# Seven Strassen-type products of a hybrid decoder layer: another order, sums kept in PSUM, four gate places, earlier operand loads

## The chip, the cores and the metric

The kernel runs on 1 core of one Trainium2 chip, as one launch. The metric is the device time of one execution in microseconds. The median of 3 runs before the change is 1610.53 us (1609.35 to 1610.55).

## The reference, cut to what matters

One decoder layer over 1024 tokens of width 1024, in float32, whose output must be met to float32-like accuracy. It has two branches that run over the same normalised input, and a merge:

```python
y_mla = mla_branch(...) * silu(gate_mla)                    # 1024 x 1024
y_ret = retention_branch(...) * silu(gate_ret)              # 1024 x 2048
merged = (sigmoid(merge_mla) * (y_mla @ w_proj_mla)
          + sigmoid(merge_ret) * (y_ret @ w_proj_ret))      # w_proj_ret: 2048 x 1024
x = x + gate * (merged @ w_out)
return rmsnorm(x, g_final)
```

The change is about `y_ret @ w_proj_ret`, the product of a 1024 x 2048 by a 2048 x 1024 matrix, and about what stands just before and behind it.

## The kernel before, in words

Each engine has its own instruction stream, written out by hand as one Python function per stage and engine; semaphores join them, and every engine works strictly in the order of its stream. So does SP, which issues almost all transfers of the last stages: a wait in SP's stream holds up each transfer written behind it.

A product in float32 is made of three TensorE matmuls on rounded halves: high times high, high times low, low times high. For every operand tile ScalarE (ACT) rounds the raw tile to its high part (`split_weight` and `high_t`), and VectorE (DVE) subtracts that from the raw tile for the low part (`lower_weight`, L615, and `low_t`, L1696).

The retention runs in 32 steps n (4 heads of 8 chunks of 128 tokens; `scalar_retention`, `vector_retention`, `tensor_retention`, `sync_retention`). At the end of each, DVE writes a gated output tile `y_ret` and SP stores it to HBM (`y_quads`). GpSimd (POOL) forms sums of token halves and head halves (`first_sums`, `other_sum`), which SP stores as `t_sums`. TensorE fills its gaps in these steps with the MLA branch's projection (L2550).

Then comes `y_ret @ w_proj_ret` as one level of the Winograd form of Strassen's method: 7 products (`RET_PRODUCTS`) in place of 8, P0 to P6 here. Each has 4 units (`QUADS`), a unit u is 24 matmuls of 128x512 into one PSUM bank (`ret_products`). The moving operand of a product is one of seven token-by-feature blocks, 2 MB in four groups of 512 KB (`load_t_operand`, L1091, into `t_raw`; then `t_hi`, `t_lo`); two products' operands have a place at a time. Group g is needed at the matmuls 6g to 6g+5 of a product's first unit. The weights are blocks of w_proj_ret or sums of blocks. POOL makes the sums (L1289, L1291, L1295), partly of a second loaded block (`load_second`), and SP loads the raw blocks ahead through a ring of three places (`load_weight`).

`RAW_BLOCK` and `t_source` give each product's operands. `GATED` names the products at whose end a quadrant of the output is complete. `ret_outputs` on DVE adds what belongs together, and `add_gated` multiplies the block by its gate and adds it to the merged tile in SBUF (two instructions). The gates come through `load_ret_t` into two places, in turn. P0's and P1's sums are copied to SBUF by ACT (`first_out`, `fifth_out`, L1717).

Two smaller streams run beside it: the row `gate` of the reference, made of 8 blocks by DVE (`weigh_gate`, L2246) and turned by four matmuls at unit `GATE_ROW_UNIT`; and w_out, loaded by `load_out_weight` and split at the units in `OUT_SPLIT`. The last stage, `tensor_output`, multiplies the merged tiles by w_out.

The order around the change: ACT and DVE treat, behind each unit u, first the outputs of u, then the weight of unit u+3, then the groups of the next product's operand (`GROUPS_SPLIT`: groups 0 and 1 behind a product's first unit, 2 behind its second, 3 behind its third), then the gate row, the merged tiles and w_out. SP issues an operand's groups in the iteration of a product's second unit (`quad == 1`), and the first operand's at the end of the retention (n = 31), behind the load of a stored half sum:

```python
pe.wait_ge(self.t_lo_ready, T_FROM + T_GROUPS * product + g + 1)   # TensorE, first unit of a product
if quad == 1 and 1 <= product < RET_PRODUCTS - 1: ...               # SP, operand of product + 1
sp.wait_ge(self.t_sum_stored, HALF_FROM + 16 * (k // 2))            # SP, load_first_half
```

Of the kernel before, what the change touches and what calls it, by code (L numbers as in the profile page):

```python
# [17 lines left out]
ALU = mybir.AluOpType  # L18
# [3 lines left out]
P = 128  # L22
# [76 lines left out]
RAW_BLOCK = (A11, A21, A12, A11, A12, A11, A22)  # L99
SECOND_BLOCK = {1: A22, 5: A21}  # L100
SUMMED = (1, 3, 4, 5)
KEPT_SUM = (1, 3, 4)
RET_UNITS = RET_PRODUCTS * QUADS
EVEN_BANKS, ODD_BANKS = (6, 7, 5, 3), (1, 2, 4, 0)
GATED = (2, 4, 5, 6)
# [3 lines left out]
SECOND_SUMS_FROM, THIRD_FROM, C_FULL_FROM = 11, 4, KD  # L109
# [7 lines left out]
OUT_BANKS = [(6, 7), (5, 3), (1, 2), (4, 0)]  # L117
# [25 lines left out]
class Layer:  # L143
# [3 lines left out]
    def __init__(self, nc, sem, a, t, d, out, pools):  # L147
# [85 lines left out]
        self.merge_t = z("merge_t", 72, [P, 2, HALF])  # L233
        merged_at = [Z + 76 * KB, Z + 80 * KB, Z + 84 * KB, H_HI_AT, H_LO_AT, Z + 96 * KB, H_HI_AT + 4 * KB, H_LO_AT + 4 * KB]
# [12 lines left out]
        for slot in range(2):  # L247
# [9 lines left out]
        self.third_out = z("third_sums", 32, [P, QUADS, HALF])  # L257
# [4 lines left out]
        out_at = [(Z + 64 * KB, Z + 68 * KB), (Z, Z + 4 * KB), (Z + 56 * KB, Z + 60 * KB)] \  # L262
            + [(H_HI_AT + (16 + 4 * n) * KB, H_LO_AT + (16 + 4 * n) * KB) for n in range(4)] + [(RING_AT, RING_AT + 4 * KB)]
# [42 lines left out]
    def semaphores(self, sem):  # L306
# [14 lines left out]
        self.x_late = sem("x_t_late_ready_then_first_and_sixth_products_summed")  # L321
# [93 lines left out]
        self.t_sum_stored = self.v_up_stored[2]  # L415

# [9 lines left out]
        self.second_sums = self.x_late  # L426
        self.third_sums = self.rot_added
# [4 lines left out]
        self.t_loaded = [sem("merge_t_even_loaded"), sem("merge_t_odd_loaded")]  # L432
        self.merge_summed = sem("merge_summed")
# [322 lines left out]
    def ret_bank(self, u):  # L756

        product, quad = divmod(u, QUADS)
        return (ODD_BANKS if product in (1, 4, 6) else EVEN_BANKS)[quad]

    def ret_block(self, tensor, gated):

        product, quad = divmod(gated, QUADS)
        tile, odd = 2 * quad + product // 2, (0, 1, 1, 0)[product]
        return tensor(tile).rearrange("p (a e n) -> p a e n", e=2, n=P)[:, :, odd, :]

    def t_source(self, product):

        quads, sums = self.d["y_quads"], self.d["t_sums"]
        return (quads[0, 0], sums[0], quads[1, 0], sums[1], quads[1, 1], sums[2], sums[3])[product]  # L770
# [236 lines left out]
    def sync_retention(self, sp):  # L1007
        d = self.d
        units = 0
        for n in range(CHUNK_STEPS):  # L1010
# [32 lines left out]
            if n + 3 < CHUNK_STEPS:  # L1043
                self.load_gate_chunk(sp, n + 3)

# [5 lines left out]
    def store_first_sums(self, sp, k):  # L1051
# [3 lines left out]
        if odd_head:  # L1055
# [4 lines left out]
            .then_inc(self.t_sum_stored, 16)  # L1060
# [6 lines left out]
    def load_first_half(self, sp, k):  # L1067
# [4 lines left out]
        sp.wait_ge(self.t_sum_stored, HALF_FROM + 16 * (k // 2))  # L1072
# [12 lines left out]
    def load_t_operand(self, sp, product, g):  # L1085
# [3 lines left out]
        else:  # L1089
            sp.wait_ge(self.ret_summed, QUADS * (product - 1))  # L1090
        sp.dma_start(self.t_raw[4 * (product % 2) + g][:, :, :],  # L1091
# [27 lines left out]
    def load_ret_t(self, sp, gated):  # L1119

        unit = 2 * KD + gated
        sp.wait_ge(self.merge_added, unit - 1)
        tile = (lambda n: self.d["act_t"][H_MLA + GATES + KD + n])
        sp.dma_start(self.merge_t[:, unit % 2, :].rearrange("p (a n) -> p a n", n=P), self.ret_block(tile, gated))\
            .then_inc(self.t_loaded[unit % 2], 16)
# [4 lines left out]
    def sync_output(self, sp):  # L1130
        a, d = self.a, self.d
        self.load_other_half(sp, CHUNK_STEPS - 1)
        self.load_weight(sp, R_RET + RING)
        self.store_first_sums(sp, CHUNK_STEPS - 1)
# [3 lines left out]
        sp.wait_ge(self.t_sum_stored, HALF_FROM + 16 * CHUNK_STEPS // 2)  # L1138
        for g in range(T_GROUPS):
            self.load_t_operand(sp, 1, g)  # L1140
        for u in range(1, RET_UNITS):
            self.load_weight(sp, R_RET + u + RING + 1)
            self.load_second(sp, u + RING + 1)
            if u == 2:
# [3 lines left out]
            product, quad = divmod(u, QUADS)  # L1148
            if quad == 1 and 1 <= product < RET_PRODUCTS - 1:
                if product == 1:  # L1150
                    for h in range(2):
                        for n in range(4):
                            sp.wait_ge(self.yr_stored[h][n], YR_FROM + 16 * 4)
                    for done, before in zip(self.half_stored, HALF_STORED_FROM):
                        sp.wait_ge(done, before + 16 * CHUNK_STEPS // 4)
                for g in range(T_GROUPS):
                    self.load_t_operand(sp, product + 1, g)
# [8 lines left out]
            if u == QUADS * 5:  # L1166
                sp.wait_ge(self.gate_step, KD)
# [1786 lines left out]
```

## Time and profile before

| | |
|---|---|
| median of 3 runs | 1610.53 us |
| the profiled execution's own time | 1610.54 us |
| its span, first to last instruction | 1608.7 us |
| TensorE busy in the span | 1548.3 us (96%) |
| VectorE, ScalarE, GpSimd busy | 994.2, 663.6, 398.7 us |
| mean granted TensorE clock | 0.992 |
| last MLA matmul starts, retention's end | 1333.15 us |
| first matmul of P0 | 1338.50 us |
| first matmul by w_out | 1514.64 us |
| last matmul starts | 1601.46 us |

Times within the span are us from its start. A matmul's row shows when it ran with its pipeline, so that rows overlap; the spacing of starts is the rate. "Idle before" is the time that the engine stood still in front of an instruction, and the arrow names what ended it.

### The profile page before, as it was taken

The numbers are of one execution on the slowest core, as the hardware profiler recorded it, in microseconds if no ns is written. First come the engines' busy times: TensorE is split into PE (matmuls) and PEld (weight loads), VectorE is DVE, ScalarE is ACT, GpSimd is POOL, SyncE is SP. The second block draws the span as 40 slices with busy tenths as digits, with TensorE's granted clock in tenths as the row PEclk, the third lists the DMA queues.
The fourth block names the chain that finished last, engine by engine and source line by source line (L and its number), as shares of the span: only waits on it lengthen the run. The fifth ranks groups of instructions, "written<-read, shape, count | busy, mean of one in ns | idle before, by whom it ended". The sixth has DMA issues, their size and how long they took to land. (4 is left out here: it accounts for less than half of the span.)

```text
span 1608.7 us, 20420 instructions
## 1 busy us (share of the span) xinstructions
PE 1548.3 (96%) x7472; PEld 1290.5 (80%) x7472; DVE 994.2 (62%) x1641; ACT 663.6 (41%) x1136; POOL 398.7 (25%) x318
## 2 busy tenths in 40 slices
PE   5999999999999999999999999999899998988998
PEld 4788888888888888788888888887687886867786
DVE  6884444444444467642666666669887875688844
ACT  7553455543333353432343433335444444424311
POOL 0033322322223201100000000027678663241000
PEclk9999999999999999999999999999999999999999
DMA  9333233322333334899265554558989879766432
GB/s 381 106 131 111 106 111 117 120 105 108 109 112 111 97 90 157 354 400 327 81 217 170 184 195 159 176 181 299 290 274 312 253 250 334 279 207 238 169 105 79
DMA packets 180355, 305.85 MB, mean 190 GB/s; under 512 B 12304, under 2 KB 117904, under 8 KB 171552
## 3 DMA queue, kind: packets, MB, share of 16 engines
q1 hardware_dynamic: 163536, 272.09, 49.4%
q10 hardware_dynamic: 12080, 15.60, 2.9%
q0 software_dynamic: 4640, 16.84, 2.6%
q8 instruction: 60, 0.98, 0.3%
q14 instruction: 39, 0.32, 0.1%
HBM read 200.42 MB, written 103.02 MB: 189 GB/s over the span
## 5 line engine op out<-in xcount | busy, mean ns | idle before, releaser
L1921 DVE TENSOR_TENSOR w_form<-w_pair,w_form 128x512 fp32r<-128x512 f32 x150 | 116.2, 776 | 124.9 <-ACT w_form L1505 123.3
L1505 ACT ACTIVATE w_form<-w_pair 128x512 fp32r<-128x512 f32 x150 | 94.7, 632 | 216.8 <-PE p_banks L2479 211.8
L1587 ACT ACTIVATE prob<-p_banks,neg_max 128x128 f32<-128x128 f32 (+3 forms) x64 | 47.5, 741 | 183.1 <-DVE neg_max L2048 183.1
L2476 PE MATMUL p_banks<-h_hi,w_form 128*128 128x512 f32 x300 | 116.9, 390 | 0.0
L2479 PE MATMUL p_banks<-h_hi,w_form 128*128 128x512 f32 x300 | 116.8, 390 | 0.0
L2478 PE MATMUL p_banks<-h_lo,w_form 128*128 128x512 f32 x300 | 116.8, 389 | 0.0
L1322 POOL DMA_DIRECT2D v_ret<-v_stage x32 | 17.5, 548 | 399.7 <-DVE v_stage L2025 399.4
L2758 PE MATMUL p_banks<-t_hi,w_hi 128*128 128x512 f32 x224 | 91.1, 407 | 19.1 <-DVE t_lo L1696 17.0
L1223 POOL TENSOR_TENSOR w_pair<-w_pair 128x512 f32<-128x512 f32 x25 | 32.5, 1299 | 235.4 <-DVE w_form L1921 235.4
L2760 PE MATMUL p_banks<-t_lo,w_hi 128*128 128x512 f32 x224 | 89.9, 401 | 0.0
L2761 PE MATMUL p_banks<-t_hi,w_lo 128*128 128x512 f32 x224 | 89.5, 400 | 0.0
L615 DVE TENSOR_TENSOR w_lo<-w_raw,w_hi 128x1024 fp32r<-128x1024 f32 (+3 forms) x63 | 70.3, 1119 | 28.7 <-ACT w_hi L594 28.2
L2518 PE MATMUL p_banks<-w_hi,h_hi 128*128 128x512 f32 x192 | 78.6, 409 | 0.6 <-DVE w_lo L615 0.6
L2478 PE MATMUL p_banks<-h_forms,w_form 128*128 128x512 f32 x200 | 77.9, 390 | 0.0
L2479 PE MATMUL p_banks<-h_sum_hi,w_form 128*128 128x512 f32 x200 | 77.9, 390 | 0.0
L2479 PE MATMUL p_banks<-h_forms,w_form 128*128 128x512 f32 x200 | 77.9, 390 | 0.0
L2476 PE MATMUL p_banks<-h_forms,w_form 128*128 128x512 f32 x200 | 77.9, 390 | 0.0
L2478 PE MATMUL p_banks<-h_sum_lo,w_form 128*128 128x512 f32 x200 | 77.9, 390 | 0.0
L2476 PE MATMUL p_banks<-h_sum_hi,w_form 128*128 128x512 f32 x200 | 77.9, 389 | 0.0
L2518 PE MATMUL p_banks<-w_lo,h_hi 128*128 128x512 f32 x192 | 76.5, 398 | 0.0
L2518 PE MATMUL p_banks<-w_hi,h_lo 128*128 128x512 f32 x192 | 76.3, 397 | 0.0
L594 ACT ACTIVATE w_hi<-w_raw 128x1024 fp32r<-128x1024 f32 (+3 forms) x63 | 53.0, 845 | 49.5 <-PE p_banks L2393 13.0
(350 smaller groups left out, 4459.6 us busy)
## 6 DMA issues: line engine op xcount, KB each, us to landing
w_pair<-in_w_pairs SPq DMA_DIRECT2D x25, 1024.0 KB, 4.8
v_ret<-v_stage POOLq DMA_DIRECT2D x32, 512.0 KB, 3.3
v_chunk<-v_ret SPq DMA_DIRECT2D x32, 512.0 KB, 4.5
w_raw<-in_w_ret SPq DMA_DIRECT2D x28, 512.0 KB, 4.6
w_raw<-in_w_dense SPq DMA_DIRECT2D x23, 512.0 KB, 5.3
act_t<-stage SPq DMA_DIRECT2D x40, 256.0 KB, 2.0
act_t<-stage_late SPq DMA_DIRECT2D x40, 256.0 KB, 2.0
ada<-in_w_ada SPq DMA_DIRECT2D x4, 2048.0 KB, 24.9
```

Source lines behind the costliest of these rows:

```text
L594: self.nc.scalar.activation(self.hi_place(r), self.split_source(r), ACT.Copy).then_inc(self.w_hi_ready, 1)
L615: self.nc.vector.tensor_tensor(self.lo_place(r), self.split_source(r), self.hi_place(r).bitcast(F32), ALU.subtract)\
L1505: self.nc.scalar.activation(self.form[f % FORM_SLOTS][:, 0, :], self.form_source(f), ACT.Copy).then_inc(self.form_hi, 1)
L1587: nc.scalar.activation(self.prob[:, g % 2, 0:width], p[:, 6:8, :].rearrange("p a n -> p (a n)")[:, 0:width], ACT.Exp, bias=self.neg_max[:, ...
L1921: nc.vector.tensor_tensor(self.form[f % FORM_SLOTS][:, 1, :], self.form_source(f), self.form[f % FORM_SLOTS][:, 0, :].bitcast(F32), ALU.su ...
L2476: self.nc.tensor.matmul(out, w_hi[:, cut], x_hi[:, q, :], start=fresh and q == 0, stop=False, skip_group_check=True)
L2478: self.nc.tensor.matmul(out, w_hi[:, cut], x_lo[:, q, :], start=False, stop=False, skip_group_check=True)
L2479: last = self.nc.tensor.matmul(out, w_lo[:, cut], x_hi[:, q, :], start=False, stop=q == KD // 2 - 1, skip_group_check=True)
L2518: ins = self.nc.tensor.matmul(self.p[:, FILL_BANKS[unit % 3], :], h[:, k, tok], w[:, cut], start=(k == 0 and kind == 0), stop=(k == KD - 1 ...
L2758: self.nc.tensor.matmul(out, self.w_hi[:, slot, cut], x_hi, start=fresh and k == 0, stop=False, skip_group_check=True)
L2760: self.nc.tensor.matmul(out, self.w_hi[:, slot, cut], x_lo, start=False, stop=False, skip_group_check=True)
L2761: last = self.nc.tensor.matmul(out, self.w_lo[:, slot, cut], x_hi, start=False, stop=k == KD - 1, skip_group_check=True)
```

## The change

The order of the products. With A11, A12, A21, A22 the four blocks of w_proj_ret:

| | before: weight, operand, what becomes of the sum | after |
|---|---|---|
| P0 | A11, quads[0,0]; ACT copies it | the same |
| P1 | A21+A22, sums[0]; ACT copies it | the same |
| P2 | A12, quads[1,0], added in PSUM onto P0; gated | A21+A22-A11, sums[1], added in PSUM onto P0; ACT copies it (`second_out`) |
| P3 | A21+A22-A11, sums[1]; DVE adds P0's copy | A12-(A21+A22-A11), quads[1,1], added in PSUM onto P1; DVE adds `second_out`; gated |
| P4 | A12-(A21+A22-A11), quads[1,1], added in PSUM onto P1; DVE adds `first_out`; gated | A12, quads[1,0], fresh; DVE adds P0's copy; gated |
| P5 | A11-A21, sums[2]; DVE adds two copies; gated | A11-A21, sums[2], added in PSUM onto P0+P2; DVE adds P1's copy; gated |
| P6 | A22, sums[3]; DVE subtracts it; gated | A22, sums[3] with its sign turned, added in PSUM onto P0+P2+P5; gated |

The operand's groups of product p+1 are issued in the iteration of p's first unit, and no longer behind a wait for every store; each product waits for its own. Its first operand is issued behind the stores of n = 29 and n = 30, and ACT and DVE split two groups at the end of step 30 and two at the end of step 31; three groups of P1's operand are issued in step 31. Gates have four places, the latter two on the place of the gate row's weights; w_out's blocks have other places and units. Stores of the odd heads' first sums count on a semaphore of their own, so that `load_first_half` waits for the even head's alone.

```diff
-RAW_BLOCK = (A11, A21, A12, A11, A12, A11, A22)
+RAW_BLOCK = (A11, A21, A11, A12, A12, A11, A22)
-GATED = (2, 4, 5, 6)
+GATED = (3, 4, 5, 6)
+T_PLACES = 4
-GATE_ROW_AT, GATE_ROW_UNIT = 4, 22
-OUT_SPLIT = {21: (0,), 25: (1, 2), 26: (3, 4), 27: (5, 6, 7)}
+GATE_ROW_AT, GATE_ROW_UNIT = 4, 24
+OUT_SPLIT = {18: (0,), 23: (1,), 25: (2, 3), 26: (4, 5), 27: (6, 7)}
+T_LOAD = {29: (0, 1), 30: (2, 3)}
+T_SPLIT = {30: (0, 1), 31: (2, 3)}
...
@@ sync_retention
             if n == CHUNK_STEPS - 1:
-                for slot in (0, 2):
-                    sp.wait_ge(*self.yr_stored_by(24 + 4 + slot - 8))
-                for g in range(T_GROUPS):
-                    self.load_t_operand(sp, 0, g)
+                for g in range(T_GROUPS - 1):
+                    self.load_t_operand(sp, 1, g)
...
+            for g in T_LOAD.get(n, ()):
+                self.load_t_operand(sp, 0, g)
...
@@ load_first_half
-        sp.wait_ge(self.t_sum_stored, HALF_FROM + 16 * (k // 2))
+        sp.wait_ge(*self.first_sums_stored(k // NT * NT - 1))
...
@@ load_ret_t
+        place = gated % T_PLACES
+        if gated >= T_PLACES:
+            sp.wait_ge(self.merge_added, 2 * KD + gated - T_PLACES + 1)
+        elif gated >= 2:
+            sp.wait_ge(self.gate_step, KD)
+        else:
+            sp.wait_ge(self.merge_added, 2 * KD - 1 + gated)
...
@@ sync_output
+            product, quad = divmod(u, QUADS)
+            if quad == 0 and 1 <= product < RET_PRODUCTS - 1:
+                for g in range(T_GROUPS):
+                    self.load_t_operand(sp, product + 1, g)
-            if quad == 1 and 1 <= product < RET_PRODUCTS - 1:
-                if product == 1:
-                    for h in range(2):
-                        for n in range(4):
-                            sp.wait_ge(self.yr_stored[h][n], YR_FROM + 16 * 4)
...
-            gated = self.gated_unit(u - 2) if u >= 2 else None
-            if gated is not None and gated + 2 < 2 * KD:
-                self.load_ret_t(sp, gated + 2)
+            if u == 13:
+                for gated in range(2, T_PLACES):
+                    self.load_ret_t(sp, gated)
+            elif T_PLACES <= u - 11 < 2 * KD:
+                self.load_ret_t(sp, u - 11)
...
@@ ret_outputs
+        if product < 3:
+            return
...
+        if product < 5:
+            dve.wait_ge(self.copied, COPIED_FROM + (2 * QUADS if product == 3 else 0) + quad + 1)
+            nc.vector.tensor_tensor(bank, bank, second if product == 3 else first, ALU.add).then_inc(self.c_full, 1)
         elif product == 5:
+            nc.vector.tensor_tensor(fifth, bank, fifth, ALU.add).then_inc(self.c_full, 1)
+        if product < 6:
+            dve.wait_ge(self.c_full, C_FULL_FROM + self.gated_unit(u) + 1)
+        self.add_gated(dve, u, fifth if product == 5 else bank)
...
@@ vector_retention
+            for g in T_SPLIT.get(n, ()):
+                self.low_t(dve, 0, g)
-        for g in range(T_GROUPS):
-            self.low_t(dve, 0, g)
```

## Rows read from the trace of the kernel before

**Rows 1.** The page's first part: busy time, share of the span, instructions.
```profile
PE 1548.3 (96%) x7472; PEld 1290.5 (80%) x7472; DVE 994.2 (62%) x1641; ACT 663.6 (41%) x1136; POOL 398.7 (25%) x318
```

**Rows 2.** Busy time by stretch: the seven products, then the products by w_out.
```profile
core 0: us, PE busy (x) PEld busy (x) DVE busy (x) ACT busy (x) POOL busy (x), PEclk, DMA share, GB/s
1333.40:1514.90 181.50, 162.41 (x679) 131.34 (x679) 135.18 (x132) 71.83 (x79) 45.50 (x19) 0.95 0.74 257
1514.90:1601.90 87.00, 86.94 (x384) 71.72 (x382) 41.55 (x69) 17.06 (x42) 0.00 (x0) 1.00 0.29 97
```

**Rows 3.** Timeline of TensorE: start, duration, instruction, idle time before and its releaser.
```profile
1331.50 0.66 PE L2706 MATMUL p_banks<-ident,out_n 128*128 128x128 f32 x4 [0.68 <-ACT out_n L1666]
...
1338.50 0.77 PE L2758 MATMUL p_banks<-t_hi,w_hi 128*128 128x512 f32 x1 [4.96 <-DVE t_lo L1696]
...
1414.86 0.80 PE L2758 MATMUL p_banks<-t_hi,w_hi 128*128 128x512 f32 x1 [4.28 <-DVE t_lo L1696]
...
1440.23 0.51 PE L2758 MATMUL p_banks<-t_hi,w_hi 128*128 128x512 f32 x1 [1.74 <-DVE t_lo L1696]
...
1459.80 0.50 PE L2758 MATMUL p_banks<-t_hi,w_hi 128*128 128x512 f32 x1 [1.56 <-DVE w_lo L615]
...
1466.40 0.50 PE L2758 MATMUL p_banks<-t_hi,w_hi 128*128 128x512 f32 x1 [2.18 <-DVE t_lo L1696]
...
1485.93 0.50 PE L2758 MATMUL p_banks<-t_hi,w_hi 128*128 128x512 f32 x1 [0.56 <-DVE w_lo L615]
...
1493.91 0.80 PE L2758 MATMUL p_banks<-t_hi,w_hi 128*128 128x512 f32 x1 [3.61 <-DVE t_lo L1696]
1494.50 0.63 PE L2760 MATMUL p_banks<-t_lo,w_hi 128*128 128x512 f32 x1
...
1499.62 0.63 PE L2760 MATMUL p_banks<-t_lo,w_hi 128*128 128x512 f32 x1
```

**Rows 4.** Who waited for whom, 1333 to 1522: us in total, times, longest.
```profile
DVE t_lo L1696 <- ACT t_hi L1691: 26.3, 12, 4.7
...
ACT t_hi L1691 <- DMA t_raw<-t_sums: 19.9, 9, 6.1
ACT t_hi L1691 <- DMA t_raw<-y_quads: 17.3, 8, 6.0
PE p_banks L2758 <- DVE t_lo L1696: 17.0, 6, 5.0
...
DVE merge_t L2142 <- DMA merge_t<-act_t: 4.5, 1, 4.5
```

**Rows 5.** Timeline of SP's issues: the first operand, P3's and P6's.
```profile
1331.59 0.36 SPq L1073 DMA_DIRECT2D half_sum<-t_sums  x1
1332.06 1.98 SPq L1091 DMA_DIRECT2D t_raw<-y_quads  x4
...
1389.33 2.15 SPq L1091 DMA_DIRECT2D t_raw<-t_sums  x4
...
1471.84 2.11 SPq L1091 DMA_DIRECT2D t_raw<-t_sums  x4
```

**Rows 6.** The tile t_raw: from issue to landing of its 28 transfers.
```profile
DMA to landing us min/median/max: 3.8/7.2/9.1
```

**Rows 7.** Timeline of VectorE: retention's last step, and a pass of P3's operand.
```profile
1328.60 0.70 DVE L2179 BATCH_NORM_STATS2 stats<-p_banks 128x6 f32<-128x512 f32 x1 [2.74 <-PE p_banks L2683]
...
1411.45 3.36 DVE L1696 TENSOR_TENSOR t_lo<-t_raw,t_hi 128x1024 fp32r<-128x1024 f32 x1
```

**Rows 8.** Timeline of GpSimd: the sum that ran beside that pass.
```profile
1411.14 2.59 POOL L1295 TENSOR_TENSOR w_kept_sum<-w_kept_sum,w_raw 128x1024 f32<-128x1024 f32 x1 [4.17 <-DMA w_raw<-in_w_ret]
```

**Rows 9.** Groups by line, 1333 to 1522: busy us, mean ns of one, idle before.
```profile
L1762 DVE TENSOR_TENSOR m_lo<-merged,m_hi_even 128x1024 fp32r<-128x1024 f32 x4 | 4.9, 1218 | 0.0
L2128 DVE TENSOR_TENSOR fifth_products<-third_sums,fifth_products 128x512 f32<-128x512 f32 x4 | 2.8, 692 | 0.4
L1717 ACT ACTIVATE first_products<-p_banks 128x512 f32<-128x512 f32 x4 | 2.3, 578 | 0.0
```

More of the change, by code:

```diff
@@ L233, in __init__ @@
         self.merge_t = z("merge_t", 72, [P, 2, HALF])
+        late_t = z("merge_t_late", 64, [P, 2, HALF])
+        self.ret_t = [place[:, n, :] for place in (self.merge_t, late_t) for n in range(2)]
         merged_at = [Z + 76 * KB, Z + 80 * KB, Z + 84 * KB, H_HI_AT, H_LO_AT, Z + 96 * KB, H_HI_AT + 4 * KB, H_LO_AT + 4 * KB]
@@ L744, in other_sums, with first_sums_stored @@
         return sum(n // NT % 2 for n in range(1, k, 2))
+    def first_sums_stored(self, k):
+        odd_head = k // NT % 2
+        done = sum(n // NT % 2 == odd_head for n in range(1, k + 1, 2))
+        return (self.fourth_stored, FOURTH_FROM + 16 * done) if odd_head else (self.t_sum_stored, HALF_FROM + 16 * done)
     def yr_stored_by(self, n):
@@ L769, in t_source @@
         quads, sums = self.d["y_quads"], self.d["t_sums"]
-        return (quads[0, 0], sums[0], quads[1, 0], sums[1], quads[1, 1], sums[2], sums[3])[product]
+        return (quads[0, 0], sums[0], sums[1], quads[1, 1], quads[1, 0], sums[2], sums[3])[product]
     def m_hi_at(self, k, n):
@@ L1090, in load_t_operand @@
             sp.wait_ge(self.ret_summed, QUADS * (product - 1))
+        if g == 0:
+            if product in (0, 3, 4):
+                last = (CHUNK_STEPS - NT if product == 0 else CHUNK_STEPS) - (1 if product == 3 else 2)
+                for n in (last - 2, last):
+                    sp.wait_ge(*self.yr_stored_by(n))
+            elif product in (1, 6):
+                sp.wait_ge(*self.first_sums_stored(CHUNK_STEPS - 1 - (NT if product == 1 else 0)))
+            else:
+                half = 0 if product == 2 else 1
+                sp.wait_ge(self.half_stored[half], HALF_STORED_FROM[half] + 16 * CHUNK_STEPS // 4)
         sp.dma_start(self.t_raw[4 * (product % 2) + g][:, :, :],
@@ L1292, in gpsimd_output @@
                 else:
-                    pool.wait_ge(self.w_lo_ready, R_RET + QUADS * (1 if product == 3 else 3) + quad + 1)
-                    first, other = (kept, raw) if product == 3 else (raw, kept)
+                    pool.wait_ge(self.w_lo_ready, R_RET + QUADS * (product - 1) + quad + 1)
+                    first, other = (kept, raw) if product == 2 else (raw, kept)
                     ins = nc.gpsimd.tensor_tensor(kept, first, other, ALU.subtract)
@@ L1705, in scalar_output @@
         consts = self.t["consts"]
-        for g in range(T_GROUPS):
-            self.high_t(act, 0, g)
         self.split_weight(act, R_RET + RING - 1)
@@ L2266, in vector_output @@
                 dve.wait_ge(self.rows_loaded, 16)
-                for half, bank in enumerate(ODD_BANKS[2:]):
+                for half, bank in enumerate(OTHER_BANKS[2:]):
                     cut = slice(half * HALF, (half + 1) * HALF)
@@ L2731, in ret_products @@
         out = self.p[:, self.ret_bank(u), :]
-        fresh = product not in (2, 4)
+        fresh = product in (0, 1, 4)
         pe.wait_ge(self.w_lo_ready, R_RET + u + 1)
@@ L2769, in tensor_merge @@
                 pe.wait_ge(self.merge_step, 2 * QUADS)
-                for half, bank in enumerate(ODD_BANKS[2:]):
+                for half, bank in enumerate(OTHER_BANKS[2:]):
                     cut = slice(half * HALF, (half + 1) * HALF)
```

131 lines of the change are left out of this document (53 added, 78 removed).

## The prediction

> **What bounds the kernel now.** I read the page's busy shares first: TensorE is busy 96% of the span [rows 1], so only two things can shorten it: less TensorE work, or fewer of its pauses. The change removes no matmul (7 products of 4 units of 24, and 4 for the gate row, before and after), so I looked for pauses. The stretches show where they lie [rows 2]: the 384 matmuls by w_out take 87.00 us, 0.2266 us each, at a granted clock of 1.00, without a gap. The 676 matmuls of the seven products would take 676 x 0.2266 = 153.2 us at that rate, but their stretch is 181.5 us long at a clock of 0.95. So 28.3 us are lost there, and that is the most that the change can win.
>
> The timeline of TensorE gives the pauses [rows 3]: 4.96 us in front of P0, 4.28 in P3, 1.74 in P4, 1.56 and 2.18 in P5, 0.56 and 3.61 in P6, together 18.9 us. The other 9.4 us are slow matmuls: behind the longest pauses they start (1499.62 - 1494.50) / 12 = 0.427 us apart, the lower of the two clock levels, 1.2 GHz. Behind 1.56 us and 2.18 us the first row takes 0.50 us where it takes 0.80 behind 3.61 us; so a short pause costs little more than itself. Counting the slow starts with their pauses, the losses are about 7.7 us at P0, 6.3 in P3, 1.9 in P4, 4.2 in P5 and 7.6 in P6, 27.7 us in all; 0.6 us is spread out.
>
> The waits say why [rows 4]: TensorE waits 17.0 us for the low part of an operand, VectorE waits 26.3 us for its high part, and ScalarE waits 19.9 + 17.3 us for the operand's transfer. It is one chain, and its start is SP's issue [rows 5]: P0's operand is issued at 1332.06, just behind L1073, when the last retention matmuls run; P3's at 1389.33 and P6's at 1471.84, each one unit (24 x 0.2266 = 5.44 us) into the product before. A transfer lands 3.8 to 9.1 us after its issue, half of them after 7.2 [rows 6]. So groups 0 and 1, which ScalarE could take 5.44 us into a product, come at about 5.4 + 7 = 12.4. VectorE, which works in order, stands still meanwhile and is late for everything behind.
>
> **Part by part.** *P0's operand.* Two groups are issued behind the store of n = 29, about 11 us earlier than now, two behind that of n = 30, about 5 earlier. Even at 9.1 us to landing [rows 6], group 0 is split before TensorE leaves the retention. Group 3 is needed 18 matmuls, 4.1 us, into P0, so its two passes of 1.22 us [rows 9] behind step 31 fit. What is late next: the passes of groups 0 and 1 now stand in front of VectorE's statistics of step 31, which start at 1328.60 [rows 7], and TensorE already waits 0.68 us for their result at 1331.50 [rows 3]. If the passes start at 1326 and one is held by a POOL sum, they end near 1329. I put 0.7 us on this (bounds: 0, and 3.2 for a landing at 9.1 us); of the 7.7 us 7.0 go. The cover is gone if the landing passes 1327, and then each us costs one.
>
> *Earlier issue of the others.* The iteration of a product's first unit is reached by SP before that unit begins, and the wait for the product before then ends at its start. So the groups are issued 5.4 us earlier and land 4 to 9 us into a product; ScalarE wants the first at 5.44 + 1.06 for a weight, and stands still 0 to 2 us where it now stands 4 to 6. SP's wait for all stores becomes one per product, for stores that have landed a product earlier. The weights of the next unit but two are issued behind 2 MB of operand; they are wanted over 10 us later. Price 0, bounds 0 and 9.1 - 5.4 = 3.7 us at one product.
>
> *P1's operand.* Three groups are issued in step 31 ahead of the last store and the second blocks for P1's four POOL sums. I put 0.5 us on P1, which has no pause now; bounds 0 and one landing's spread, 9.1 - 3.8 = 5.3.
>
> *Four gate places.* VectorE's one wait of 4.5 us for a gate [rows 4] stands right before the 4.28 us pause in P3. A gate is now requested at least four blocks ahead, so the wait goes; with the earlier operand all 6.3 us of P3 go. Bounds: 6.3, and 1.8 less if the POOL sum of [rows 8] is still in the way.
>
> *Sums kept in PSUM.* VectorE makes 13 passes per quad for outputs now (2 in P2, 1 in P3, 3 in P4, 4 in P5, 3 in P6) and 11 after (3, 3, 3, 2 in P3 to P6): 8 passes of 0.69 us [rows 9], 5.5 us less in all. ScalarE makes 4 more copies of 0.58 us [rows 9], hidden: it is busy 71.8 of 181.5 us [rows 2]. TensorE accumulates on a bank that was copied a product earlier; a matmul that adds is not seen to cost more than one that starts a sum (P2's now, without a pause). Price on TensorE 0.
>
> *Is VectorE fast enough?* A unit of P4 needs three output passes, one for a weight, one for an operand group on average and one for the merged tile: 3 x 0.69 + 3 x 1.22 = 5.73 us against TensorE's 5.44. With one pass for w_out P4 asks 4 x 5.73 + 1.22 = 24.1 us, P5 with its half-size merged pass 4 x 5.20 + 1.22 = 22.0, P3 some 19.3, P6 less; a product is 21.8 us of TensorE. Group 3's low part, behind the third unit's outputs, has 5.44 + 4.08 = 9.5 us from that unit's end and 4.5 us of own work before it: 5.0 us of slack. P4 eats 1.8 of it, and POOL's sums the rest: beside a sum of 2.59 us [rows 8] a pass of 1.22 us took 3.36 [rows 7]. P4 has four such sums; at 1.5 us each, P5's group 3 comes about 1.3 late, and P6's about as late. With restarts I put 1.8 us on P5 and 1.8 on P6; bounds 0, and what they lose now, 4.2 and 7.6.
>
> *A rule on that row.* The Trainium skill (SBUF — State Buffer, "Who interferes with whom") says that a VectorE instruction with two SBUF inputs contends with a GpSimd instruction that reads SBUF, and that whichever comes second is blocked until the first is done. The 3.36 us of [rows 7] agree with it. By that rule each of P4's four sums could hold VectorE for its whole length rather than my 1.5 us, and that is the second rival.
>
> *The tail.* w_out's blocks 2 to 5 come at P6's start, 6 and 7 behind the gate row; the last two are split behind unit 27 and wanted 6 x 12 x 0.2266 = 16.3 us into the next stage. Price 0; bounds 0 and 3.6, the longest pause that a late split makes in P6 now [rows 3].
>
> *Sum.* The profiled execution took 1610.54 us, its span 1608.7 and 1.8 around it; the median of the runs is 1610.53, so the sum holds for both. Recovered: 28.3 less what stays, 0.7 + 0.5 + 1.8 + 1.8 = 4.8, is 23.5 us. 1610.5 - 23.5 = **1587.0 us**.
>
> **The rivals.** *VectorE becomes the bound in P4 to P6.* For it: 24.1 us asked in 21.8, and POOL's sums on top. Against it: it stood still 26.3 us in this stretch, which its work now may use. P5 and P6 would keep their 4.2 + 7.6 us, with P0 and P1 as forecast: 28.3 - 11.8 - 1.2 = 15.3 recovered, 1595.2 us.
>
> *The issue is not earlier.* SP waits in order for the gate row's step and for gate places; if these hold it into the second unit, the loads start when they do now, and P3 to P6 keep 20.0 us. Only P0's 7.0 and a little go: about 1603.5 us. Against it: SP's iterations run a unit ahead.
>
> *Slower: the queue is crowded before P1.* P1 needs 2 MB of operand, 2 MB of weights and 2 MB of second blocks, 6 MB, which is 23 us at the stretch's 257 GB/s [rows 2], as much as P0 lasts. With three operand groups ahead, each POOL sum may wait for its second block, and the place for the next is freed only by that sum, so that the delay repeats. At 9.1 us for each of four units it costs 36.4 us, and 1610.5 - 24.0 + 36.4 = 1623 us (24.0: the gain without my term for P1). It decides for slower from 24.0 / 4 = 6.0 us per unit. Against it: today the same bytes come in one product later and P1 never pauses.
>
> *Nothing to see:* the pauses won return in other places.
>
> **How the numbers follow.** The forecast has 0.60, VectorE as the bound 0.20, no earlier issue 0.08, crowding 0.07, nothing 0.05. This kernel's runs tell a difference of 0.2% (3.2 us) from none. The first three are faster by more: 0.88; the same 0.05; slower 0.07. The forecast's own range is 1583 to 1592; with VectorE as the bound added, and its price open upwards by the 4.8 us of terms that I put on P0 to P6, the range is 1582.5 (all 28 us) to 1600. That leaves out 0.20.
>
> **What would show it.** Right: P0's first matmul less than 2 us behind the last MLA matmul; no pause over 3 us and a clock of 0.98 or more in the products; ScalarE's wait for t_raw's transfers well under half of 37 us; no gate wait. Pauses at the fourth group in P5 and P6, with a blocked pass before them, are the terms that I kept. Wrong: pauses in P1 released by a weight's low part (crowding), a wait of ScalarE for t_raw as long as now (issue not earlier), or a pause over 2 us in front of the last transposes of the retention (the split moved there).

## The result, and the profile after

The changed kernel takes 1590.89 us, the median of 4 runs (1589.84 to 1592.50); the kernel before took 1610.54 beside it (4 runs, 1609.35 to 1613.73). The ratio is 0.9876 (0.9859 to 0.9893): 19.6 us faster, 3.9 us above the forecast of 1587.0 and inside its range. The profiled execution took 1592.50 us, 18.0 less than the one of before.

The page, and busy time by stretch (products, w_out), answer to [rows 1, 2]:

```profile
PE 1542.7 (97%) x7472; PEld 1286.7 (81%) x7472; DVE 1003.9 (63%) x1633; ACT 665.6 (42%) x1140; POOL 400.3 (25%) x318
```
```profile
core 0: us, PE busy (x) PEld busy (x) DVE busy (x) ACT busy (x) POOL busy (x), PEclk, DMA share, GB/s
1333.84:1496.60 162.76, 156.34 (x678) 127.57 (x676) 140.32 (x125) 71.30 (x81) 47.26 (x19) 0.99 0.79 275
1496.60:1583.60 87.00, 87.00 (x385) 71.91 (x383) 38.80 (x66) 15.46 (x40) 0.00 (x0) 1.00 0.28 97
```

The last stage is as long as before. From P0's first matmul to the first by w_out it is 162.8 us, where it was 1514.64 - 1338.50 = 176.1. VectorE has 8 passes of 0.69 us fewer, and yet it is busier in the products (140.3 us; 135.2 in [rows 2]). The end of this section shows why.

TensorE's timeline (answers to [rows 3]): the last transposes, the last MLA matmul, P0's first, every pause in the products, and the second start behind the longest:

```profile
1331.97 0.66 PE L2722 MATMUL p_banks<-ident,out_n 128*128 128x128 f32 x4 [1.35 <-ACT out_n L1688]
...
1333.61 0.39 PE L2566 MATMUL p_banks<-y_hi,w_lo 128*128 128x512 f32 x1
1333.84 0.40 PE L2768 MATMUL p_banks<-t_hi,w_hi 128*128 128x512 f32 x1
...
1357.04 0.50 PE L2768 MATMUL p_banks<-t_hi,w_hi 128*128 128x512 f32 x1 [1.25 <-DVE w_lo L622]
...
1360.38 0.50 PE L2768 MATMUL p_banks<-t_hi,w_hi 128*128 128x512 f32 x1 [0.33 <-DVE t_lo L1720]
...
1362.65 0.50 PE L2768 MATMUL p_banks<-t_hi,w_hi 128*128 128x512 f32 x1 [0.62 <-DVE t_lo L1720]
...
1407.29 0.50 PE L2768 MATMUL p_banks<-t_hi,w_hi 128*128 128x512 f32 x1 [0.79 <-DVE t_lo L1720]
...
1454.56 0.79 PE L2768 MATMUL p_banks<-t_hi,w_hi 128*128 128x512 f32 x1 [3.43 <-DVE t_lo L1720]
1455.15 0.63 PE L2770 MATMUL p_banks<-t_lo,w_hi 128*128 128x512 f32 x1
```

P0 starts directly behind the last MLA matmul. The pauses are 2.2 us in P1, 0.79 in P3, 3.43 in P5, 6.4 together (18.9 before); only P5's is followed by slow matmuls, (1457.71 - 1455.15) / 6 = 0.427 us apart at a granted clock of 0.50. The waits from 1320 to 1500 answer to [rows 4]; the row of VectorE's wait for a gate is gone:

```profile
ACT t_hi L1715 <- DMA t_raw<-y_quads: 5.3, 4, 3.3
PE p_banks L2768 <- DVE t_lo L1720: 5.2, 4, 3.4
ACT t_hi L1715 <- DMA t_raw<-t_sums: 4.0, 4, 2.9
DVE t_lo L1720 <- ACT t_hi L1715: 3.6, 3, 2.6
```

SP's issues (answers to [rows 5]): P0's operand 13.4 and 6.0 us earlier than in [rows 5], P2's and P6's. The last two rows are P5's first matmul, and SP's one wait from 1447 to 1453.

```profile
1318.70 1.03 SPq L1114 DMA_DIRECT2D t_raw<-y_quads  x2
...
1326.09 1.05 SPq L1114 DMA_DIRECT2D t_raw<-y_quads  x2
...
1361.91 2.22 SPq L1114 DMA_DIRECT2D t_raw<-t_sums  x4
...
1451.66 1.97 SPq L1114 DMA_DIRECT2D t_raw<-t_sums  x4
```
```profile
1446.88 0.39 PE L2768 MATMUL p_banks<-t_hi,w_hi 128*128 128x512 f32 x1
```
```profile
SPq L579 <- DVE w_lo L622: 5.3, 1, 5.3
```

Counted from the first matmul of the product before, the operands of P2 to P6 are issued at 4.9, 4.9, 4.3, 2.9 and 4.8 us; before the change it was 4.8, 4.8, 14.0, 8.5 and 12.0. So those of P4 to P6 come 5.6 to 9.7 us earlier, those of P2 and P3 no earlier. Ahead of P6's, SP stands 5.3 us before the load of a weight, whose place is free only when VectorE has made an earlier weight's low part: the operand waits for VectorE, too, through SP's order.

And what P1 and P5 wait for, VectorE's passes and GpSimd's sums (answers to [rows 7, 8]; the first two rows are the retention's end):

```profile
1325.69 3.46 DVE L1720 TENSOR_TENSOR t_lo<-t_raw,t_hi 128x1024 fp32r<-128x1024 f32 x2
1329.08 0.69 DVE L2195 BATCH_NORM_STATS2 stats<-p_banks 128x6 f32<-128x512 f32 x1
...
1353.84 3.15 DVE L622 TENSOR_TENSOR w_lo<-w_kept_sum,w_hi 128x1024 fp32r<-128x1024 f32 x1 [4.01 <-ACT w_hi L601]
...
1442.68 3.42 DVE L1720 TENSOR_TENSOR t_lo<-t_raw,t_hi 128x1024 fp32r<-128x1024 f32 x1
...
1451.13 3.38 DVE L1720 TENSOR_TENSOR t_lo<-t_raw,t_hi 128x1024 fp32r<-128x1024 f32 x1
```
```profile
1353.50 2.40 POOL L1311 TENSOR_TENSOR w_kept_sum<-w_raw,w_second 128x1024 f32<-128x1024 f32 x1 [0.87 <-DMA w_second<-in_w_ret]
...
1442.39 2.63 POOL L1313 TENSOR_TENSOR w_raw<-w_raw,w_second 128x1024 f32<-128x1024 f32 x1 [7.91 <-DMA w_second<-in_w_ret]
...
1450.86 2.56 POOL L1313 TENSOR_TENSOR w_raw<-w_raw,w_second 128x1024 f32<-128x1024 f32 x1 [1.33 <-DMA w_second<-in_w_ret]
```

The pass that P5's group 3 waits for starts 0.27 us behind a sum, takes 3.38 us instead of 1.22, ends at 1454.51, and TensorE goes on at 1454.56. The pass that P1's first matmul waits for (1353.84) is held likewise: at 1.22 us it would have ended at 1355.06, before P0's end at 1355.8. From 1353 to 1452 eleven of VectorE's passes take 3.0 to 3.4 us in this way (four over 2.5 us in all of the products before the change); that is the extra busy time.

### The profile page after: what moved, and what is told of

Same layout as the page of the kernel before. It is cut to its first block and busy times, and to the rows that moved or that the text cites. A ratio compares the mean times of both kernels' runs of the same rounds, so it can differ in the third digit from the quotient of the medians.

```text
span 1590.7 us, 20410 instructions
## 1 busy us (share of the span) xinstructions
PE 1542.7 (97%) x7472; PEld 1286.7 (81%) x7472; DVE 1003.9 (63%) x1633; ACT 665.6 (42%) x1140; POOL 400.3 (25%) x318
```

## The experiments

Each was timed beside the kernel before. The stages ahead of the change differ by up to 8 us between profiled executions (the transposes of step 28 start at 1307.86 after, at 1315.82 in one experiment), so beside the ratio stands a stretch read from the trace: (a) from the transposes of step 29 to P0's first matmul, (b) from there to the first by w_out. It is one execution of each kernel, and (a) alone lies between 17.6 and 20.4 us in the kernels that have the changed kernel's split of P0's operand (e1, e2, e4, e6, e7), with a pause of 1.2 to 3.4 us before the last transposes. So differences of a + b under some 3 us show nothing.

| kernel | median us | ratio to before (interval) | a | b | a + b |
|---|---|---|---|---|---|
| before | 1610.54 | | 22.25 | 176.14 | 198.4 |
| changed | 1590.89 | 0.9876 (0.9859 to 0.9893) | 17.81 | 162.76 | 180.6 |
| changed, again | 1595.17 | 0.9896 (0.9874 to 0.9919) | 17.64 | 162.35 | 180.0 |
| e1 short sums | 1585.03 | 0.9832 (0.9819 to 0.9846) | 20.44 | 153.63 | 174.1 |
| e2 issue a unit later | 1603.36 | 0.9948 (0.9933 to 0.9963) | 20.39 | 168.97 | 189.4 |
| e3 first operand late | 1593.07 | 0.9889 (0.9874 to 0.9904) | 21.65 | 157.88 | 179.5 |
| e4 group 3 a unit earlier | 1595.96 | 0.9898 (0.9883 to 0.9913) | 20.21 | 161.90 | 182.1 |
| e5 before, issue earlier | 1607.89 | 0.9973 (0.9963 to 0.9984) | 22.24 | 171.03 | 193.3 |
| e6 two gate places | 1597.38 | 0.9909 (0.9890 to 0.9929) | 17.69 | 167.01 | 184.7 |
| e7 sums wait for VectorE | 1592.39 | 0.9881 (0.9866 to 0.9896) | 18.95 | 160.53 | 179.5 |
| e9 one group in step 30 | 1595.38 | 0.9893 (0.9879 to 0.9907) | 17.06 | 161.31 | 178.4 |
| e8 three edits | 1590.76 | 0.9867 (0.9853 to 0.9880) | 17.06 | 158.75 | 175.8 |
| e11 five edits | 1588.24 | 0.9854 (0.9833 to 0.9875) | 17.06 | 159.05 | 176.1 |
| e12 five, P2 and P3 free | 1589.19 | 0.9854 (0.9838 to 0.9871) | 17.40 | 159.40 | 176.8 |

**The changed kernel again.** 

> The changed kernel itself once more, as the measure for the others on this chip: 1590 to 1592 us. If its pauses depend on how two streams happen to meet, the pauses in P1, P3 and P5 keep their places, but not their lengths.

The median is 1595.17, not 1590 to 1592: three of the six runs took 1590.5 to 1592.0, three 1598.4 to 1600.6, and the trace is of one of the former. What the latter lost isn't shown. The pauses of P1 keep their lengths (1.22, 0.33 and 0.62), those of P3 and P5 their places:

```profile
1408.42 0.50 PE L2768 MATMUL p_banks<-t_hi,w_hi 128*128 128x512 f32 x1 [2.08 <-DVE t_lo L1720]
...
1454.02 0.50 PE L2768 MATMUL p_banks<-t_hi,w_hi 128*128 128x512 f32 x1 [1.75 <-DVE t_lo L1720]
```

Two small ones are new (0.56 in P5, 0.29 in P6).

**e1: GpSimd's sums cut short.** 

> Of the 16 weight sums on GpSimd, 12 take 32 columns instead of 1024, and P1's four become a fill that reads nothing; the rest of each sum is left out. Waits and order stay. Theory A (GpSimd's sums block VectorE's passes, and the blocked passes make the four pauses that are left): no VectorE pass of two SBUF inputs over 1.4 us between the products' start and end, pauses in P1, P3 and P5 gone, 6 to 9 us faster than the changed kernel, 1582 to 1585 us. Rival B (VectorE has too much work of its own in P4): the pause in P5 stays at 2 us or more, gain under 3 us, 1588 or more. Rival C (operands land late): pauses stay, and ScalarE waits for t_raw in front of them.

```diff
-ins = nc.gpsimd.tensor_tensor(kept, raw, second, ALU.add)
+ins = nc.gpsimd.memset(kept, 0.0)
-ins = nc.gpsimd.tensor_tensor(raw, raw, second, ALU.subtract)
+ins = nc.gpsimd.tensor_tensor(raw[:, 0:32], raw[:, 0:32], second[:, 0:32], ALU.subtract)
...
```

The products without any pause, in the same columns as above:

```profile
1335.91:1489.54 153.63, 153.63 (x678) 127.13 (x676) 116.64 (x124) 71.61 (x80) 14.40 (x19) 1.00 0.82 289
```

Theory A: VectorE does the same passes in 116.6 us instead of 140.3, none over 1.3 us, and the transfers are as many, at 289 GB/s. So the sums, not the transfers and not VectorE's own work, make the pauses. SP, too, is on time: the operands of P2 to P6 are issued 0.2 to 0.8 us into the product before. Two limits: a sum cut short also gives ScalarE its weight sooner, which e1 doesn't tell from the hold (it bears on P1's 1.25 us, released by a weight's low part); and P0 starts 2.6 us later here (a), by a pause of 2.71 us before the last transposes, which gives what follows some slack; e3 shows how much.

**e2: operands of P2 to P6 issued a unit later, as before the change.** 

> Only the issue of the operands of P2 to P6 goes back to the iteration of a product's second unit. Theory A (the early issue carries the gain in P3 to P6, some 12 of the 19.6 us): 6 to 13 us slower than the changed kernel, 1597 to 1604 us, ScalarE's wait for t_raw back to 25 us or more. Rival (the four gate places and the fewer VectorE passes carry it): within 3 us of the changed kernel, at most 1594 us.

```diff
-            if quad == 0 and 1 <= product < RET_PRODUCTS - 1:
+            if quad == 1 and 1 <= product < RET_PRODUCTS - 1:
```

ScalarE's waits for t_raw from 1320 to 1506, and the longest pause (P5):

```profile
ACT t_hi L1715 <- DMA t_raw<-y_quads: 15.6, 6, 8.3
ACT t_hi L1715 <- DMA t_raw<-t_sums: 15.0, 6, 7.3
```
```profile
1463.06 0.79 PE L2768 MATMUL p_banks<-t_hi,w_hi 128*128 128x512 f32 x1 [6.59 <-DVE t_lo L1720]
```

Theory A: the waits are 30.6 us again (9.3 after), and 9 us of a + b go; 2.6 of them lie in (a), ahead of the edit, 6.2 in the products. The operands of P2 to P6 are issued 7.2 to 16.8 us into the product before.

**e5: the earlier issue alone, on the kernel before.** 

> One part alone: the kernel before with nothing but the operands of P2 to P6 issued in the iteration of the unit before, 5.4 us earlier. Theory A (the earlier issue carries most of the gain in P3 to P6, as the 8 to 12 us lost without it say): ScalarE's wait for t_raw falls from 37 us to under 15, P0's 7.7 us stay, the gate wait of 4.5 us and its pause in P3 may stay, about 8 to 12 us faster than before, ratio 0.9925 to 0.995. Rival B (the new order, PSUM sums and gate places are needed for it, since VectorE or the gates are next): under 5 us faster, ratio above 0.997.

```diff
-            if quad == 1 and 1 <= product < RET_PRODUCTS - 1:
+            if quad == 0 and 1 <= product < RET_PRODUCTS - 1:
```

The waits from 1320 to 1500, and the two longest pauses in the products (P3, P5):

```profile
DVE merge_t L2142 <- DMA merge_t<-act_t: 6.4, 2, 4.5
ACT t_hi L1691 <- DMA t_raw<-y_quads: 6.5, 5, 4.7
...
ACT t_hi L1691 <- DMA t_raw<-t_sums: 3.0, 5, 1.6
```
```profile
1420.63 0.79 PE L2758 MATMUL p_banks<-t_hi,w_hi 128*128 128x512 f32 x1 [5.87 <-DVE t_lo L1696]
...
1469.93 0.50 PE L2758 MATMUL p_banks<-t_hi,w_hi 128*128 128x512 f32 x1 [3.00 <-DVE t_lo L1696]
```

Rival B holds in time, and theory A only in its first sentence: ScalarE waits 9.5 us instead of 37, but the kernel gains 0.27%, 4.4 us. P3's pause is longer than before (5.87 against 4.28): VectorE's wait for a gate ahead of it stays (4.50 us; 4.5 in [rows 4]), and the two passes before that wait are held (3.42 us each, from 1403.49).

**e6: two gate places.** 

> One part undone: the changed kernel with two gate places, each gate requested as before the change, when the block before but one is done. Theory A (my step on the gates): VectorE's wait of 4.5 us for a gate returns in P3, and a pause with it; 2 to 5 us slower than the changed kernel, ratio to before 0.990 to 0.993. Rival B (VectorE lags by its own work and held passes, so that a gate lands before it is asked): no wait for a gate above 1 us, within 1.5 us of the changed kernel, ratio 0.987 to 0.990.

```diff
-T_PLACES = 4
+T_PLACES = 2
...
-            if u == 13:
-                for gated in range(2, T_PLACES):
-                    self.load_ret_t(sp, gated)
-            elif T_PLACES <= u - 11 < 2 * KD:
-                self.load_ret_t(sp, u - 11)
+            gated = self.gated_unit(u - 2) if u >= 2 else None
+            if gated is not None and gated + 2 < 2 * KD:
+                self.load_ret_t(sp, gated + 2)
```

The wait for a gate from 1320 to 1500, and the longest pause:

```profile
DVE merge_t L2154 <- DMA merge_t<-act_t: 9.5, 2, 8.0
```
```profile
1454.51 0.50 PE L2764 MATMUL p_banks<-t_hi,w_hi 128*128 128x512 f32 x1 [3.75 <-DVE w_lo L622]
```

Theory A, with the wait at another place: the pause is at P4's end, on a weight's low part that stands behind the gated output. It costs 4 us (a + b 184.7 against 180.6; 4.3 of (b), with (a) alike).

**e3: the first operand late, as before.** 

> One part undone: the changed kernel with P0's operand issued at the end of the retention's last step and split behind it, as before the change; P1's operand behind that. Theory A (my step on P0): the 4.96 us pause and the slow matmuls behind it come back, 7.7 us, and the 1.35 us pause before the last transposes shrinks to the 0.68 of before; so 6 to 7 us slower than the changed kernel, 1597 to 1601. Rival B (the early operand only moves the loss to the retention's end and to P1): within 2 us of the changed kernel, 1591 to 1595.

```diff
-T_LOAD = {29: (0, 1), 30: (2, 3)}
-T_SPLIT = {30: (0, 1), 31: (2, 3)}
+T_LOAD = {}
+T_SPLIT = {}
...
             if n == CHUNK_STEPS - 1:
-                for g in range(T_GROUPS - 1):
-                    self.load_t_operand(sp, 1, g)
+                for g in range(T_GROUPS):
+                    self.load_t_operand(sp, 0, g)
...
-        self.load_t_operand(sp, 1, T_GROUPS - 1)
...
         self.load_second(sp, QUADS)
         self.store_other_sum(sp, CHUNK_STEPS - 1)
+        for g in range(T_GROUPS):
+            self.load_t_operand(sp, 1, g)
...
```

All its pauses from P0's start to the end of P6:

```profile
1338.45 0.77 PE L2773 MATMUL p_banks<-t_hi,w_hi 128*128 128x512 f32 x1 [4.44 <-DVE t_lo L1721]
...
1410.50 0.50 PE L2773 MATMUL p_banks<-t_hi,w_hi 128*128 128x512 f32 x1 [0.33 <-DVE t_lo L1721]
...
1455.74 0.50 PE L2773 MATMUL p_banks<-t_hi,w_hi 128*128 128x512 f32 x1 [1.43 <-DVE t_lo L1721]
```

I had expected 6 to 7 us, and it is nothing: rival B. P0's pause comes back with its slow matmuls, (a) is 3.8 us longer, and (b) 4.9 us shorter: P1's pauses go, P3's and P5's are 0.33 and 1.43 us. What feeds P1 to P5 runs at its own pace; TensorE waits for it either at P0 or later. That is not all: the edit also puts P1's first second block ahead of P1's operand (issued at 1340.76 and 1344.41; after at 1342.56 and 1334.15), and the first sum of P1 starts at 1347.39, 2.8 us earlier than after. How much of P1's gain is order and how much is slack, e3 doesn't tell.

**e4: group 3 split behind the second unit.** 

> Only the split of an operand's fourth group moves, from behind a product's third unit to behind its second. Theory A (what is left is one late fourth group, in P5 and P3, held up behind a blocked pass): the pauses at the 19th matmul of P3 and P5 go, 4 to 7 us faster than the changed kernel, 1584 to 1587 us; P1's pauses of 2 us stay. Rival B (VectorE's total work in P4 is the bound): the pause moves to a weight's low part in P5 or to P6, gain under 2 us.

```diff
-GROUPS_SPLIT = ((0, 1), (2,), (3,), ())
+GROUPS_SPLIT = ((0, 1), (2, 3), (), ())
```

VectorE's held pass, and TensorE's longest pause in the products:

```profile
1455.81 3.37 DVE L622 TENSOR_TENSOR w_lo<-w_raw,w_hi 128x1024 fp32r<-128x1024 f32 x1
```
```profile
1459.24 0.50 PE L2768 MATMUL p_banks<-t_hi,w_hi 128*128 128x512 f32 x1 [4.38 <-DVE w_lo L622]
```

No gain. Another pass meets the sum, and the pause is on a weight's low part at P5's second unit, as rival B has it; its reason, VectorE's own work, is what e1 speaks against.

**e7: sums of P2, P3, P5 behind VectorE's work for a unit.** 

> The changed kernel, in which GpSimd starts each weight sum of P2, P3 and P5 only when VectorE has finished what it does behind the unit before, so that the 2.6 us of a sum lie beside VectorE's wait for the next unit and its passes that read PSUM, not beside a pass with two SBUF inputs. The work is the same. Theory A (what P3 and P5 still lose is passes held by such sums): no low part above 1.5 us in P2 to P5 except beside P1's sums, pauses in P3 and P5 under 1 us, 2 to 5 us faster than the changed kernel, 1587 to 1590. Rival B (VectorE's own work, 24.1 us asked in P4's 21.8, makes the delay; the held passes only show it): the pause in P5 stays, within 1 us of the changed kernel. Rival C: the sums now come late for ScalarE, new pauses on a weight's low part, 2 us slower or more.

```diff
+                    pool.wait_ge(*self.behind_unit(QUADS * (product - 1) + quad - 1))
...
+    def behind_unit(self, u):
+        if u in (3, 15):
+            return self.w_lo_ready, R_RET + u + RING + 1
+        if u == 18:
+            return self.out_lo_ready, 1
+        if u > 15:
+            return self.m_lo_ready, u - 15
+        return self.gate_step, u - GATE_ROW_AT + 1
```

P3's and P5's pauses:

```profile
1410.07 0.50 PE L2780 MATMUL p_banks<-t_hi,w_hi 128*128 128x512 f32 x1 [1.96 <-DVE t_lo L1732]
...
1455.82 0.50 PE L2780 MATMUL p_banks<-t_hi,w_hi 128*128 128x512 f32 x1 [0.30 <-DVE t_lo L1732]
```

P5's is 0.30 us where it was 3.43, P3's 1.96 where it was 0.79, and the time is the same within its spread (a + b 1.1 us less). Without the edit the repeated trace has 1.75 in P5 and 2.08 in P3, so P3's growth is not the edit's, and P5's fall is 1.5 us against the nearer of the two traces. Three low parts of P2 to P5 still take 3.1 to 3.4 us (from 1382.53, 1406.91 and 1445.83), against theory A. If it holds, it holds for P5 only: in P4 there are output passes to lay a sum beside, in P1 and P2 none.

**e9: one group of P0's operand behind step 30, three behind step 31.** 

> The changed kernel with one group of P0's operand split behind step 30 and three behind step 31, in place of two and two. Theory A (the pause before the last transposes comes from the two low parts that stand ahead of step 31's statistics on VectorE): that pause falls from 1.2 to 3.4 us to 0.7, P0 starts without a pause, 0.5 to 2.5 us faster than the changed kernel, 1589 to 1592. Rival B: the third low part behind step 31 comes too late for P0's seventh to nineteenth matmuls, a pause of 1 us or more in P0, same time or slower, 1592 to 1596.

```diff
-T_SPLIT = {30: (0, 1), 31: (2, 3)}
+T_SPLIT = {30: (0,), 31: (1, 2, 3)}
```

The pause before the last transposes is 0.67 us, and (a) is 17.06, 0.75 less than after, as theory A has it; P0 has no pause. The runs (1592.29 to 1598.06) can't show so little: the profiled one, 1598.06, lost 8.0 us ahead of step 28.

**e8: e7 and e9 together, and P1's first two second blocks ahead of its operand.** 

> Three edits on the changed kernel together: the weight sums of P2, P3 and P5 beside VectorE's output passes; one group of P0's operand behind step 30, three behind step 31; and the first two second blocks and the second weight of P1 issued ahead of P1's operand and of the last stores. Theory A (the three pauses that are left have these three causes): 676 x 0.2266 = 153.2 us of products with under 2 us of pauses, 1583 to 1586, as fast as the kernel with shortened sums (1585.03). Rival B (VectorE's own work bounds P4 and P5): P5's pause stays, 1588 to 1591. Rival C: P1's operand, now behind the second blocks, comes late and P1 starts with a pause of 1 us or more.

```diff
             if n == CHUNK_STEPS - 1:
-                for g in range(T_GROUPS - 1):
-                    self.load_t_operand(sp, 1, g)
+                pass
...
-        self.load_t_operand(sp, 1, T_GROUPS - 1)
-        self.store_first_sums(sp, CHUNK_STEPS - 1)
-        self.load_weight(sp, R_RET + RING + 1)
         self.load_second(sp, QUADS)
+        self.load_weight(sp, R_RET + RING + 1)
+        self.load_second(sp, QUADS + 1)
+        for g in range(T_GROUPS):
+            self.load_t_operand(sp, 1, g)
+        self.store_first_sums(sp, CHUNK_STEPS - 1)
...
```

GpSimd's second sum for P1, and what TensorE then waited for:

```profile
1356.22 2.39 POOL L1313 TENSOR_TENSOR w_kept_sum<-w_raw,w_second 128x1024 f32<-128x1024 f32 x1 [7.61 <-DMA w_raw<-in_w_ret]
```
```profile
1363.86 0.50 PE L2782 MATMUL p_banks<-t_hi,w_hi 128*128 128x512 f32 x1 [2.68 <-DVE t_lo L1734]
```

4.8 us less of a + b than after, though not the 1583 to 1586 of theory A. The weight block of P1's second unit was now the late one (the expectations count it as the third, from P0's last): in SP's order it stands behind the stores, it was issued at 1349.49 and landed at 1356.15. P5 keeps a pause of 1.69 us here, with e7's edit in.

**e11: that weight ahead of the operand too, and w_out's first block split behind unit 23.** 

> The kernel with three edits, and two more: the third weight of P1 issued ahead of P1's operand too, and w_out's first block split behind unit 23 instead of 18, which takes one pass of 1.22 us out of P4 on VectorE. Theory A (the 2.68 us pause left in P1 came from that weight's late transfer, and the 1.69 us pause left in P5 from VectorE having no idle time in P4): both under 0.7 us, 3 to 4 us faster than with three edits, ratio to before 0.983 to 0.9855; the stretch from P0's first matmul to the first by w_out 154.5 to 156.5 us (158.75 with three edits). Rival B (six megabytes in 23 us are the limit before P1, whatever their order): a pause of 2 us or more in P1 or P2 stays, released by an operand's low part that landed late.

```diff
         self.load_second(sp, QUADS + 1)
+        self.load_weight(sp, R_RET + RING + 2)
...
-OUT_SPLIT = {18: (0,), 23: (1,), 25: (2, 3), 26: (4, 5), 27: (6, 7)}
+OUT_SPLIT = {23: (0, 1), 25: (2, 3), 26: (4, 5), 27: (6, 7)}
```

Its pauses in the products, all of them:

```profile
1383.03 0.50 PE L2781 MATMUL p_banks<-t_hi,w_hi 128*128 128x512 f32 x1 [1.24 <-DVE t_lo L1733]
...
1407.14 0.50 PE L2781 MATMUL p_banks<-t_hi,w_hi 128*128 128x512 f32 x1 [2.06 <-DVE t_lo L1733]
```

P1 and P5 have no pause any more, as theory A said; but with P1 on time two others stand in P2 and P3, the latter with 2.0 us of slow starts behind it, and (b) is what it was. It is e3's lesson again. By medians 1588.24 us is the lowest of the kernels that do all the work; its interval overlaps that of the changed kernel.

**e12: e11 with the sums of P2 and P3 free again.** 

> The kernel with five edits, but the weight sums of P2 and P3 start again when their blocks have landed; only those of P5 wait for VectorE. Theory A (in P1 and P2 VectorE has no output passes to lay a sum beside, so the wait only moved two sums onto the fourth group's low part, which took 3.14 and 3.10 us there): the pauses of 1.24 us in P2 and 2.06 us in P3 shrink to under 1 us together, the stretch of the products is 155.5 to 157.5 us (159.05 with five edits), 1.5 to 3.5 us faster, ratio to before 0.983 to 0.985. Rival B (a held pass lies somewhere in P1 and P2 in either case, and there is no slack for it with P0 early): pauses of 2 us or more in P2 and P3 stay, released by a low part of a weight or an operand; ratio 0.9845 to 0.9865.

The edit takes e7's wait away for those two products. The held pass ahead of P3's fourth group (VectorE), and P3's pause:

```profile
1402.76 3.22 DVE L622 TENSOR_TENSOR w_lo<-w_kept_sum,w_hi 128x1024 fp32r<-128x1024 f32 x1
```
```profile
1407.17 0.50 PE L2776 MATMUL p_banks<-t_hi,w_hi 128*128 128x512 f32 x1 [2.07 <-DVE t_lo L1728]
```

Rival B. The pauses are the same to 0.1 us (1.32 in P2, 2.07 in P3); only another pass is the held one. In P2 each unit has one sum of 2.4 us or more on GpSimd and 2.5 to 4.9 us of passes with two SBUF inputs on VectorE (1.22 us for the weight and for each group, 1.28 for the gate row), and no moment at which a sum starts was found that keeps them apart. Laid end to end they are, by estimate, 4 x 2.4 + 8 x 1.22 + 4 x 1.28 = 24.5 us in a product of 21.8: within P2 alone there is no such moment for all four.

## Why the prediction was right, and where not

*P0's operand.* The step was right at its place: no pause before P0, and 1.35 us before the last transposes where it was 0.68, so 0.67 lost for a forecast of 0.7, by the mechanism named (passes ahead of the statistics, one of them held). The size was partly luck: with the same split that pause was 1.22 us in the repeated trace, 1.32 in e6, and 2.58 to 3.39 in e1, e2, e4 and e7, where VectorE waits 1.3 to 2.1 us for the operand's high part; over 2 us was the prediction's own sign of a split that moved its loss there. And its 7.0 us were not a gain of 7.0. By e3 the step, with the order of P1's loads that comes with it, is worth nothing by itself, since what it saves at P0 is waited for in P1, P3 and P5. **The sum added the stretches as if each could be won alone**; that is the part that failed, and the total hid it.

*Earlier issue.* Right in effect: ScalarE's waits fell from 37.2 to 9.3 us. Without it the changed kernel loses 9 us (e2); alone it gains 5 of a + b (e5), so it is worth less without the rest, the gates among it. The mechanism was wrong in two places. P6's operand was not issued one unit into P5 before the change but 12.0 us (1471.84 - 1459.80), and P4's and P5's 14.0 and 8.5 us in. And SP does not reach a product's first iteration before that product starts: it stands behind VectorE's low parts and the gate row, and the issues came 2.9 to 4.9 us into the product where the sum had the start. What came earlier are the operands of P4 to P6; P2 and P3 got theirs no earlier. With the sums cut short (e1) all five issues come where the prediction put them.

*P1.* 2.2 us of pauses, 3.0 with the slower starts behind them, for a forecast of 0.5, within its bounds. The cause is the crowding of the third rival, in small, together with the hold: GpSimd's first second block was issued at 1342.56 and its sum started at 1350.23, and the weight's low part, late by that, met the next sum (1353.84). It didn't repeat from unit to unit.

*Gates.* By e6 four places are worth 4 us; but with two it is P4's end that loses, not P3.

*Sums kept in PSUM.* No price on TensorE shows: P2, whose sums are added onto P0's, takes 96 x 0.2267 = 21.76 us without a pause. What the new order with these sums brings by itself wasn't tried alone; without the parts of e2, e3 and e6 (9, -1 and 4 us) some 6 us of the 17.8 remain for it and for what the parts do together, and as pauses here can't be won one by one, that is no measure of it.

*VectorE in P4 to P6.* The term that was most wrong in size. P5 lost 3.43 us of pause and 1.8 us of slow starts, 5.2, for a forecast of 1.8; P6, with the same forecast, lost nothing, and P3, put at nothing, lost 1.1. A held pass lost 2.2 us (3.42 - 1.22), where I had put 1.5. The rule of the Trainium skill (SBUF — State Buffer, "Who interferes with whom") describes what the trace shows: the pass waits for the whole sum, and with the sums cut short (e1) no pause was left. With 0.7 + 0.5 + 1.8 + 1.8 = 4.8 forecast and 0.9 in front of and in P0, 3.0 in P1, 1.1 in P3 and 5.2 in P5, 10.2 found, 18.0 us were recovered in the profiled execution, not 23.5. In the repeated trace P5's pause is 1.75 us and P3's 2.08, so where a sum falls differs from run to run.

*Rivals.* VectorE as the bound (1595.2) was half right: P5's loss stayed, P6's went, and it is the sums in its way, not its own work. Crowding came in small (P1). That the issue is not earlier came true for P2 and P3 alone: for P3 by the gate row's step, as the rival has it (SP waits 4.9 us there), for P2 by a weight's place. And there was something to see.

## What to carry to other kernels

Pauses on one chain of suppliers are not terms to be added. When an edit starts the consumer earlier, ask how far ahead the suppliers of the next stages are, and undo the edit alone: e3 showed that the one at P0 was worth nothing by itself. When a slow helper engine holds a fast one, moving the held pass finds another pass to hold (e4, e12). Taking the helper's work away is what helped clear of the spread (e1); moving it beside passes that don't collide took P5's pause in e7 and e11, but not in e8, and where both engines' colliding work is longer than the stage, no place is left for it.

## What the runs showed of the hardware

- A pass of 128x1024 held by a GpSimd sum ends 1.1 us behind the sum's end (1442.39 + 2.63 = 1445.02; 1442.68 + 3.42 = 1446.10), about its own length, as if it had only begun then. All eleven of the changed kernel end 1.08 us behind it. `scalar_tensor_tensor` with two SBUF inputs is held like `tensor_tensor`: the gate row's pass took 3.41 us in e12 at 1375.05, and 1.28 unheld.
- The length of a pause alone doesn't say whether the clock falls. Around a pause of 2.06 us in e11 the granted clock was 0.79, with eight starts about 0.42 us apart from 1408.65 on; around 2.08 us in the repeated trace (1404 to 1414) and 2.68 us in e8 it stayed at 1.00. The stretch, its length, TensorE's busy time and rows, the granted clock, the transfers' share and GB/s, in e11 and e8:

```profile
1404.00:1412.00 8.00, 5.94 (x19) 0.79 0.98 349
```
```profile
1360.00:1366.00 6.00, 3.32 (x15) 1.00 1.01 390
```
